# Block inversion of a gated DeltaNet layer: transposed forms of two levels by 32x32 block transpositions on VectorE, half of the third level's first form left out

## The edit

Four edits. (1) The 32x32 diagonal blocks come out of the substitution transposed; one block transposition on VectorE (`turn`) makes the plain form, and ScalarE spreads it under the row masks (`plain`); the matmuls by the identity (`v0`) and their evictions are gone. (2) The second level computes one form by matmul (`y4`, 8 in place of 16 per group), ScalarE evicts that half, and VectorE makes the other by a block transposition of 32x32 blocks, 256 columns per group. (3) The third level's first form is computed only in the quarter that is read later, one event for both groups of a round. (4) The waits that `v0` held before its banks were used move to `x4`. The names of buffers and semaphores are left out below.

```diff
@@ -544,18 +546,18 @@
                         + [("sub", h, "j", j) for j in range(BLK - 1)] + [("sub", h, "r", n) for n in range(4)] + [("sub", h, "o")])
 
             def spread(h):
-                return [("init", h, rnd, p) for rnd in range(2) for p in range(2)]
+                return [("init", h, rnd, p) for rnd in range(2) for p in range(2)] + [("turn", h)]
 
             def inversion(h):
                 prev, nxt = h - 1, h + 1
                 more = f if h < B_HEADS - 1 else fe
-                put(("v0", h, 1, 0), ("v0", h, 1, 1))
                 f(2)
                 if h:
                     put(("osum", prev, 0), ("osum", prev, 1))
                 conv("Q", h, 0)
                 f(1)
                 stage("x4", h)
+                stage("plain", h)
                 conv("Q", h, 1, 2)
                 f(2)
                 stage("y4", h)
@@ -608,7 +610,6 @@
             put(("lev",), ("subc", 0, 0), ("subc", 0, 1), ("diag", 0, 0), ("diag", 0, 1), *sub_pieces(0))
             f(25)
             put(*spread(0))
-            put(("v0", 0, 0, 0), ("v0", 0, 0, 1))
             conv("V", 0, 0, 1, 2, 3, 4)
             put(("silu", "V", 0))
             inversion(0)
@@ -624,8 +625,7 @@
                         9: [("subc", h, 1), ("diag", h, 0), ("diag", h, 1), taps[3]], 10: sub[0:2], 11: sub[2:3],
                         12: [("qtr", h - 1, 0), ("qtr", h - 1, 1)] + sub[3:4], 13: sub[4:6], 14: taps[4:5],
                         15: sub[6:9] + [("rq", h - 1)], 16: sub[9:12] + [("silu", "V", h)], 17: sub[12:14], 18: sub[14:17],
-                        19: sub[17:20], 20: sub[20:22], 21: sub[22:24], 22: sub[24:] + spread(h) + [("wrest", 4 * h + 4)] * (h < B_HEADS - 1),
-                        23: [("v0", h, 0, 0), ("v0", h, 0, 1)]}
+                        19: sub[17:20], 20: sub[20:22], 21: sub[22:24], 22: sub[24:] + spread(h) + [("wrest", 4 * h + 4)] * (h < B_HEADS - 1)}
                 for s in range(NT):
                     for n, st in enumerate("abc"):
                         m = 3 * s + n
@@ -1132,14 +1132,19 @@
                     h = e[1]
                     act.wait_ge(o_ms, h + 1)
                     sc.activation(stats1[:, 3], stats1[:, 3], ACT.Sqrt).then_inc(o_fac, 1)
-                elif e[0] == "v0":
+                elif e[0] == "plain":
+
                     h, rnd, p = e[1:]
-                    act.wait_ge(i_v0[p], 2 * h + rnd + 1)
-                    sc.activation(tri[:, rnd, p, 0], tri64(tri_bank(rnd, p))[:, 0], ACT.Copy).then_inc(i_t0[p], 1)
+                    d, lo = unit_group(rnd, p)
+                    act.wait_ge(turn_done, h + 1)
+                    for q in range(2):
+                        ins = sc.activation(tri[:, rnd, p, 1, :, 2 * BLK * q:2 * BLK * (q + 1)],
+                                            sub_turn[:, 8 * d + lo:8 * d + lo + 4], ACT.Copy, scale=q_mask[:, q:q + 1])
+                    ins.then_inc(tt_plain[p], 1)
                 elif e[0] == "y4":
                     h, rnd, p = e[1:]
                     act.wait_ge(i_y4[p], 2 * h + rnd + 1)
-                    sc.activation(tri[:, rnd, p], tri64(tri_bank(rnd, p)), ACT.Copy).then_inc(i_t4[p], 1)
+                    sc.activation(tri[:, rnd, p, 0], tri64(tri_bank(rnd, p))[:, 0], ACT.Copy).then_inc(i_t4[p], 1)
                 elif e[0] == "x5":
                     h, rnd, p = e[1:]
                     act.wait_ge(i_x5[p], 2 * h + rnd + 1)
@@ -1547,9 +1552,9 @@
 
                         hf = e[3] % 2
                         if e[3] < 2:
-                            link(ve.tensor_scalar(sub_r[:, :, BLK * hf:BLK * hf + BLK], sub_t, dh_mask[:, hf:hf + 1], None, ALU.mult))
+                            link(ve.tensor_scalar(sub_r[:, :, BLK * hf:BLK * hf + BLK], turned(sub_t), dh_mask[:, hf:hf + 1], None, ALU.mult))
                         else:
-                            link(ve.scalar_tensor_tensor(sub_r[:, :, BLK * hf:BLK * hf + BLK], turned(sub_t), dh_mask[:, 2 + hf:3 + hf],
+                            link(ve.scalar_tensor_tensor(sub_r[:, :, BLK * hf:BLK * hf + BLK], sub_t, dh_mask[:, 2 + hf:3 + hf],
                                                          sub_r[:, :, BLK * hf:BLK * hf + BLK], ALU.mult, ALU.add))
                     else:
                         ve.transpose(sub_blk.rearrange("p m (h a) -> p a m h", h=2), sub_r.rearrange("p a b -> p (a b)")).then_inc(sub_done, 1)
@@ -1559,9 +1564,18 @@
                     d, lo = unit_group(rnd, p)
                     dve.wait_ge(sub_done, h + 1)
                     for q in range(2):
-                        ins = ve.tensor_scalar(tri[:, rnd, p, 1, :, 2 * BLK * q:2 * BLK * (q + 1)],
+                        ins = ve.tensor_scalar(tri[:, rnd, p, 0, :, 2 * BLK * q:2 * BLK * (q + 1)],
                                                sub_blk[:, 8 * d + lo:8 * d + lo + 4], q_mask[:, q:q + 1], None, ALU.mult)
                     ins.then_inc(tt_init[p], 1)
+                elif e[0] == "turn":
+                    dve.wait_ge(sub_done, e[1] + 1)
+                    ve.transpose(sub_turn.rearrange("p m a -> p (m a)"), sub_blk.rearrange("p m a -> p (m a)")).then_inc(turn_done, 1)
+                elif e[0] == "y4":
+
+                    h, rnd, p = e[1:]
+                    dve.wait_ge(i_t4[p], 2 * h + rnd + 1)
+                    ve.transpose(tri[:, rnd, p, 1].rearrange("p c i -> p (c i)"),
+                                 tri[:, rnd, p, 0].rearrange("p c i -> p (c i)")).then_inc(i_r4[p], 1)
                 elif e[0] == "x4":
                     h, rnd, p = e[1:]
                     d = p
@@ -1890,29 +1904,21 @@
                         tok = slice(c * P, (c + 1) * P)
                         ins = te.matmul(bank[6 + g][:, cc * P:(cc + 1) * P], k_c[:, h % 2, tok], q_c[:, tok], start=True, stop=True)
                     ins.then_inc(gramq_full, 1)
-                elif e[0] == "v0":
-                    h, rnd, p = e[1:]
-                    pe.wait_ge(tt_init[p], 2 * h + rnd + 1)
-                    if rnd == 0:
-                        pe.wait_ge(gk_done, 2 * h + 2)
-                        if h:
-                            for j in range(2):
-                                pe.wait_ge(*evicted(("qtr", h - 1, j)))
-                    elif h:
-                        pe.wait_ge(rec_s, h * 14)
-                        pe.wait_ge(rec_oa, h * O1_ACT)
-                    dst = tri64(tri_bank(rnd, p))
-                    for c in range(4):
-                        for q in quads:
-                            ins = te.matmul(dst[q, 0, c], tri[q, rnd, p, 1, c], ident[q, q], start=True, stop=True)
-                    ins.then_inc(i_v0[p], 1)
                 elif e[0] in ("x4", "x5"):
                     h, rnd, p = e[1:]
                     d, lo = unit_group(rnd, p)
                     k = 2 * h + rnd
                     if e[0] == "x4":
-                        pe.wait_ge(i_t0[p], k + 1)
+                        pe.wait_ge(tt_init[p], k + 1)
                         pe.wait_ge(diag_done[d], h + 1)
+                        if rnd == 0:
+                            pe.wait_ge(gk_done, 2 * h + 2)
+                            if h:
+                                for j in range(2):
+                                    pe.wait_ge(*evicted(("qtr", h - 1, j)))
+                        elif h:
+                            pe.wait_ge(rec_s, h * 14)
+                            pe.wait_ge(rec_oa, h * O1_ACT)
                     else:
                         pe.wait_ge(i_t4[p], k + 1)
                     dst = tri64(tri_bank(rnd, p))
@@ -1920,23 +1926,33 @@
                         for q in quads:
                             ins = te.matmul(dst[q, 0, c], wq[q, d, lo + c, 0, q], tri[q, rnd, p, 0, c], start=True, stop=True)
                     ins.then_inc((i_x4 if e[0] == "x4" else i_x5)[p], 1)
-                elif e[0] in ("y4", "y5"):
+                elif e[0] == "y4":
                     h, rnd, p = e[1:]
                     k = 2 * h + rnd
-                    if e[0] == "y4":
-                        pe.wait_ge(i_m4[p], k + 1)
-                        right = inX
-                    else:
-                        pe.wait_ge(i_e5[p], k + 1)
-                        right = inE
+                    pe.wait_ge(i_m4[p], k + 1)
+                    pe.wait_ge(tt_plain[p], k + 1)
                     dst = tri64(tri_bank(rnd, p))
                     for c in range(4):
                         for q in quads:
-                            te.matmul(dst[q, 0, c], tri[q, rnd, p, 1, c], right[q, rnd, p, c], start=True, stop=True)
+                            ins = te.matmul(dst[q, 0, c], tri[q, rnd, p, 1, c], inX[q, rnd, p, c], start=True, stop=True)
+                    ins.then_inc(i_y4[p], 1)
+                elif e[0] == "y5" and e[3] == 0:
+
+                    h, rnd = e[1:3]
+                    k = 2 * h + rnd
+                    for p in range(2):
+                        pe.wait_ge(i_e5[p], k + 1)
```

(19 more changed lines are left out.)

## The program it belongs to

```python
def gated_delta_chunked(q, k, v, g, beta):      # one direction
    ...
    kb = k * beta[..., None]
    lower = jnp.where(strict, jnp.einsum('bnhcd,bnhed->bnhce', kb, k) * decay, 0.0)
    a_mat = jnp.eye(CHUNK, dtype=q.dtype) + lower
    rhs = jnp.concatenate([v * beta[..., None], kb * jnp.exp(gc)[..., None]], axis=-1)
    sol = lax.linalg.triangular_solve(a_mat, rhs, left_side=True, lower=True, unit_diagonal=True)
    u, w = sol[..., :dv], sol[..., dv:]
    ...
    def step(state, xs):
        q_i, qk_i, u_i, w_i, k_i, gl_i = xs
        v_new = u_i - jnp.einsum('bhck,bhkv->bhcv', w_i, state)
        o_i = jnp.einsum('bhck,bhkv->bhcv', q_i, state) + jnp.einsum('bhce,bhev->bhcv', qk_i, v_new)
        state = state * jnp.exp(gl_i)[..., None, None] + jnp.einsum('bhck,bhcv->bhkv', k_i, v_new)
        return state, o_i
```

## Baseline

| | |
|---|---|
| time, median of 3 | 1385.36 us (1385.02 to 1390.39) |
| span of the profiled execution | 1388.3 us |
| TensorE busy, whole span | 1324.7 us, 95% |
| VectorE / ScalarE busy, whole span | 815.0 us, 59% / 684.5 us, 49% |
| TensorE busy in 100 us, from 700 to 1200 us | 98.06, 98.05, 98.06, 97.56, 98.05 us |
| VectorE busy in the same stretches | 74.73, 73.24, 74.77, 77.27, 77.97 us |
| ScalarE busy in the same stretches | 58.85, 60.10, 61.10, 57.72, 58.05 us |
| chain that ended last | TensorE 86%, VectorE 6%, ScalarE 4% |

### Profiler output for the unedited kernel

How to read it: one execution, slowest core, us unless ns; L and a number is a source line. 1 busy time by engine, 2 the same in 40 slices (tenths; PEclk the granted TensorE clock), 3 DMA queues, 4 the chain that set the end, 5 groups by cost and what they waited for, 6 DMA issues and landing times.

```text
span 1388.3 us, 25735 instructions
## 1 busy us (share of the span) xinstructions
PE 1324.7 (95%) x9981; PEld 982.5 (71%) x9981; DVE 815.0 (59%) x2284; ACT 684.5 (49%) x1757; POOL 237.5 (17%) x164
## 2 busy tenths in 40 slices
PE   5999999999999997889999999999999999998998
PEld 4866766667644445678888888888888888865543
DVE  6335444445345426785768777787777777743243
ACT  6155464564444433437376473664746646443121
POOL 7211010111001122204032030220311303100000
PEclk9999999999999999889999999999999999999999
DMA  5110011120211122001111021110201101053121
GB/s 189 31 46 25 22 31 31 32 76 31 92 58 50 46 78 77 31 17 47 32 47 47 22 72 32 47 47 17 77 32 47 47 17 62 1 212 107 31 76 76
DMA packets 19416, 74.81 MB, mean 54 GB/s; under 512 B 3040, under 2 KB 3296, under 8 KB 17760
## 3 DMA queue, kind: packets, MB, share of 16 engines
q1 hardware_dynamic: 19296, 73.18, 15.5%
HBM read 61.04 MB, written 12.12 MB: 53 GB/s over the span
## 4 chain that ended last, share of the span: by engine, by line
PE 86%; DVE 6%; ACT 4%; issue 2%; DMA 2%; POOL 0%; SPq 0%; DVEq 0%; POOLq 0%
PE bank L1747 21%; PE bank L1650 17%; PE bank L1722 8%; PE bank L1787 4%; PE bank L1677 4%; PE bank L1762 3%; PE bank L1703 3%; PE bank L1688 3%; PE bank L1921 2%; PE bank L1839 2%; PE bank L1846 2%; PE bank L1935 2%; PE bank L1872 2%; PE bank L1938 2%; PE bank L1821 2%; PE bank L1820 2%
## 5 line engine op out<-in xcount | busy, mean ns | idle before, releaser
L1747 PE MATMUL bank<-hn_hi,w_hi 128*128 128x512 f32 x512 | 223.4, 436 | 0.5 <-ACT arena L1044 0.5
L1747 PE MATMUL bank<-hn_hi,w_lo 128*128 128x512 f32 x512 | 202.5, 396 | 0.0
L1747 PE MATMUL bank<-hn_lo,w_hi 128*128 128x512 f32 x512 | 201.3, 393 | 0.0
L1650 PE MATMUL bank<-hn_hi,w_hi 128*128 128x512 f32 x320 | 136.6, 427 | 0.5 <-ACT arena L979 0.2
L1650 PE MATMUL bank<-hn_hi,w_lo 128*128 128x512 f32 x320 | 125.8, 393 | 0.0
L1650 PE MATMUL bank<-hn_lo,w_hi 128*128 128x512 f32 x320 | 125.6, 392 | 0.0
L1722 PE MATMUL bank<-arena 128*128 128x512 f32 x256 | 119.0, 598 | 0.0
L919 POOL TENSOR_TENSOR w_lo<-arena,w_hi 128x1024 fp32r<-128x1024 f32 x24 | 61.4, 2559 | 321.8 <-ACT w_hi L1075 321.8
L1747 PEld LDWEIGHTS bank<-hn_hi,w_lo 128*128 128x128 f32 x512 | 96.8, 189 | 22.3
L1258 DVE CUSTOM_DVE_ANT_0 arena<-bank,arena 128x384 f32<-128x384 f32 (+1 forms) x128 | 70.1, 581 | 67.1 <-issue 66.8
L1747 PEld LDWEIGHTS bank<-hn_hi,w_hi 128*128 128x128 f32 x512 | 97.6, 191 | 16.4 <-ACT arena L1044 0.7
(11 more groups left out here) (234 smaller groups left out, 2653.9 us busy)
## 6 DMA issues: line engine op xcount, KB each, us to landing
arena<-in_w SPq DMA_DIRECT2D x52, 512.0 KB, 3.6
arena<-in_x SPq DMA_DIRECT2D x16, 512.0 KB, 4.7
arena<-gc_scratch SPq DMA_DIRECT2D x8, 1024.0 KB, 5.1
x_scratch<-arena SPq DMA_DIRECT2D x8, 512.0 KB, 2.6
arena<-x_scratch SPq DMA_DIRECT2D x8, 512.0 KB, 3.7
out<-arena SPq DMA_DIRECT2D x8, 512.0 KB, 2.6
oT_scratch<-arena SPq DMA_DIRECT2D x7, 512.0 KB, 5.2
arena<-oT_scratch SPq DMA_DIRECT2D x7, 512.0 KB, 8.2
```

The costliest lines, as they stand in the source:

```text
L1650: ins = te.matmul(bank[r % 2][:], wp[:, tile % 2, k], hp[:, k, hf * HALF:(hf + 1) * HALF], start=(k == 0 and m == 0), stop=(k == KT - 1 an ...
L1747: ins = te.matmul(b[:], wp[:, t % 2, k], hp[:, k, hf * HALF:(hf + 1) * HALF], start=(k == 0 and m == 0), stop=(k == KT - 1 and m == 2))
```

## Measured

Faster: a run takes 2.7% less time than it did.

The changed kernel takes 1349.14 us (median of 4, 1347.07 to 1351.6), against 1385.26 us in the same runs for the kernel before. The ratio is 0.9728 with a 95% interval from 0.9711 to 0.9745, so about 36 us or 2.7% less. The profiled execution spans 1345.3 us. Part of the surplus is the granted clock, 0.88 of full speed in before from 1240 to 1280 us, from the last inversion on, and 1.00 in after from 1180 to 1280 us, which holds the same work.

The account below looks back on a forecast made before the run. TensorE, 97 to 98% busy from 700 to 1200 us, was taken as the bound: 39 us of matmuls plus 10.2 us of waits make 49, less 14 given back, 35 us gained; 1350 us predicted, range 1340 to 1363.

Parts of the forecast that it names:

- Size of the removed work: TensorE in each head's inversion: removed turning 2.0 us, second level 1.9, third level 1.0; 4.9 us per head, 39 over eight.
- The wait that would go: TensorE's 1.46 us wait for VectorE at the turning of the starting blocks disappears, 10.2 us in seven heads.
- What is given back: VectorE's added 3.4 us per head causes waits before Q.K products and last off-diagonal products; 14 us off over eight heads.
- The forecast wait of about 1 us before the last off-diagonal products: Third level's ScalarE and VectorE copies, behind the same queues, cost another 1 us or so before those products.
- Eight heads alike: Every head's inversion was counted as saving the same 4.9 us of TensorE matmuls, 39 us over eight.
- The way to slower: VectorE, held at the four transpositions, delays taps, SiLU and copies over 6.5 us per head, ending near 1390 us; slower 0.03.

## Afterwards

### Why the prediction was right, and where its terms were off

**Main cause.** The kernel became 36 us faster (1385.26 to 1349.14 us) because TensorE, busy 98% of the time from 700 to 1200 us, got rid of 80 matmuls per head, and because a wait for VectorE went with the first 32 of them. With the same matmuls put back as work that nobody reads and that waits for nothing new, the kernel took 1378.59 us, 29 us more than the changed kernel and 9.6 us less than the kernel before as timed beside it (1388.19 us). So 26 to 29 us of the gain is TensorE's time. The rest, 7 to 10 us, has the size of the wait: TensorE stood 10.2 us in seven heads before it could turn the starting blocks, and neither the changed kernel nor the one with unread work has that wait. No run put the wait back alone, but per head the two agree: a head stayed 1.5 us shorter with the work put back, and the wait in a head was 1.46 us.

**Size of the removed work: right.** The forecast took 4.9 us per head from the stretches that the matmuls filled. A head shrank by 5.4 us (88.03 to 82.65 us between inversions). Putting the matmuls back as unread work brought back 3.9 us of that, and it also filled a new wait of 0.8 us per head before the last off-diagonal products: 3.9 and 0.8 are 4.7, near the 4.9. With the second level's 32 matmuls alone a head grew by 1.8 us, against 1.94 read from their stretch.

**The wait that would go: right.** The first product of the second level needs the same starting blocks as the turning did, but comes later in TensorE's order; in heads 1 to 7 no wait for them is left.

**What is given back: right in direction, mis-sized in its parts.** VectorE's new work was put at 3.4 us per head, from a 512-wide transposition of 1.04 us that was already there. The new 512-wide one took 0.71 us and the four 256-wide ones 1.49 us together, 2.2 us. The forecast let TensorE come to the Q.K products 5.4 us sooner and the SiLU that they need end only about 1 us sooner, against 3.4 us of slack, and put the wait at 0.7 us (these figures give 1.0). Counted from the substitution's own transposition (768.19 us before, 762.69 after), the products came 5.3 us sooner, as forecast, but the SiLU ended 2.4 us sooner. So that wait did not come: the SiLU ended 0.5 us ahead of the products. The forecast had left out that VectorE, too, was waiting for TensorE: before, it stood idle for 4.3 us in that inversion until the sums over both directions were ready, after for 0.4 us. By these traces its new work went mostly into time in which it had stood idle. With each new transposition done twice the wait came, 1.4 us per head, and the kernel took 1361.99 us. The forecast wait of about 1 us before the last off-diagonal products came, 0.8 us in each of heads 1 to 6, 4.9 us together. It hung on the order of VectorE's copies: when VectorE, with all its transpositions kept, copied first what those products read, that wait vanished in heads 1 to 7 and the kernel took 1342.93 us.

**Eight heads alike: wrong.** The sum counted head 0 with the rest. There the inversion begins at 590.30 us before and 590.36 after and reaches the second half of the last block at 625.3 and 625.7: no gain. From 590 to 600 us VectorE is the busier engine there (9.1 of the 10 us before, 9.8 after), and TensorE's waits in the stretch from 560 to 630 us were 10.3 us before (6.6 and 2.4 for VectorE, 1.3 for ScalarE) and 13.3 us after (4.6, 4.4 and 4.3, all for VectorE). The granted clock from 590 to 630 us was lower as well, 0.79 after against 0.90 before. The work taken from TensorE turned into waiting and into slower matmuls; how much went to which no run separates.

**Luck in the number.** A forecast of 35 us over eight equal heads is 4.4 us per head. Head 0 gave nothing, and heads 1 to 5 gave 5.4 each, because they gave back 0.8 us and not the 1.7 forecast. The two errors offset each other, so the mechanism was right and the closeness of 1350 to 1349.14 us is partly luck.

**The way to slower** was that VectorE, held in order at the transpositions, would delay all that stands behind them by over 6.5 us per head. The mechanism is real, as the doubled transpositions show: 18.0 us more of VectorE's work cost 12.9 us. At single size it stayed inside the slack of the Q.K products, and a head became shorter, not longer.

The Trainium skill, "VectorE: DVE Perf Modes", section "The three transpose paths", says that VectorE transposes independent 32x32 blocks only. This fits the place of the change: the two levels whose second form moved to VectorE have blocks of 16 and 32 rows, and the third, with blocks of 64, kept what it computes of both forms on TensorE. No run here tried the third on VectorE.

### What to carry to other kernels

Where one engine is busy 98% of a stage, read the price of what is removed from the stretch that it fills on that engine, first start to next start, and then ask for each engine that takes the work over how far ahead of its reader it is now: here 3.4 us of slack shrank to 0.5, and of the next 2.25 us per head on VectorE 1.4 came back as a wait of TensorE. Ask as well whether that engine waits for the busy one: such idle time takes up new work, here some 4 us per head. Take the stages one by one before multiplying: the first head, in which TensorE waited over 10 us, gained nothing from a lighter TensorE. Where results leave an engine that works in order, copy first what the bottleneck reads next; here that alone was worth a further 0.5% (ratio 0.9674 against 0.9728).

### What the runs showed of the hardware

Two transpositions on VectorE with the same 512 columns of float32 differ by half: 1.08 us (median of 8) for the one whose output is also reordered with a stride, 0.71 us for the one that reads and writes in order. What of this is the stride was not tried by itself. The 256-wide ones took 0.42 us each (median of 32), and four in a row 1.49 us in all.
